# GpSimd order in a scan, routing split in attention, and stores moved to ScalarE's queue

**Profile.** One profiled execution on the slowest core, in us unless ns is written; L12 is line 12 of the kernel. 1 busy time (PEld: TensorE's weight loads), 2 busy tenths in 40 slices (PEclk: granted clock), 3 DMA queues, 4 the chain that ended last, 5 costly groups with the idle time before them and its releaser, 6 DMA issues.

```text
span 2768.1 us, 44089 instructions; the slowest of 8 cores (2735.1 to 2768.1 us)
## 1 busy us (share of the span) xinstructions
PE 1844.2 (67%) x13368; PEld 1118.3 (40%) x13368; DVE 1240.4 (45%) x2558; ACT 1089.1 (39%) x1955; POOL 798.2 (29%) x969
## 2 busy tenths in 40 slices
PE   1687787888687777777786468675166566656540
PEld 0343443444333333333343245553155455545530
DVE  0455565555757547637737036655521111111118
ACT  1565666666544543443453145342022111212213
POOL 3333333333121231241121232200244433334410
PEclk9888898999899989999899678777588877878875
DMA  8566565768322431342331673211749999999969
GB/s 184 115 121 134 124 155 121 148 134 224 123 107 78 139 133 71 119 141 77 115 114 62 195 160 107 84 54 46 151 91 184 184 182 187 186 184 180 186 205 313
DMA packets 140932, 388.84 MB, mean 140 GB/s; under 512 B 34839, under 2 KB 65943, under 8 KB 118816
## 3 DMA queue, kind: packets, MB, share of 16 engines
q0 software_dynamic: 74704, 165.80, 34.0%
q1 hardware_dynamic: 56784, 186.67, 20.5%
q10 hardware_dynamic: 9216, 33.56, 3.7%
HBM read 680.56 MB, written 87.03 MB: 277 GB/s over the span
## 4 chain that ended last, share of the span: by engine, by line
PE 30%; DMA 26%; DVE 19%; issue 13%; POOL 7%; ACT 3%; DVEq 1%; SPq 1%; ACTq 0%; POOLq 0%
PE bank L557 9%; DMA s_wring_<-w2r 7%; DVE s_cacc L1588 6%; PE bank L537 6%; DMA s_wring<-w2r 5%; PE bank L950 4%; DMA s_xt<-xseq 2%; DMA s_xTs<-xT_seq 2%; PE bank L832 2%; DMA s_yin<-x1s 2%; POOL s_xTb L2130 2%; DMA x1s<-s_x1o 2%; DMA s_wring<-yk 2%; DVE s_Cm L1606 1%; PE bank L964 1%
## 5 line engine op out<-in xcount | busy, mean ns | idle before, releaser
L557 PE MATMUL bank<-s_wsb,s_xTb 128*128 128x512 bf16 x1536 | 374.8, 399 | 36.8 <-DMA s_wsb<-wst 17.4
L1588 DVE SCALAR_TENSOR_TENSOR s_cacc<-s_pre,s_convw,s_cacc 128x512 f32<-128x512 f32 x480 | 360.3, 751 | 42.3 <-ACT s_cacc L1053 6.8
L2061 DVE TENSOR_TENSOR s_hgT<-bank,s_silu 128x512 bf16<-128x512 f32 x64 | 44.1, 691 | 517.6 <-PE bank L950 517.3
L950 PE MATMUL bank<-s_xbT,s_wring_ 128*128 128x128 bf16 x2304 | 162.7, 241 | 127.5 <-DMA s_wring_<-w2r 127.5
L557 PEld LDWEIGHTS bank<-s_wsb,s_xTb 128*128 128x128 bf16 x1536 | 150.2, 102 | 217.1 <-issue 89.3
L2130 POOL TENSOR_SCALAR s_xTb<-s_xTs,s_gmix 128x512 bf16<-128x512 f32 x128 | 200.3, 1566 | 95.9 <-DMA s_xTs<-xT_seq 95.3
L950 PEld LDWEIGHTS bank<-s_xbT,s_wring_ 128*128 128x128 bf16 x2304 | 158.0, 110 | 129.6 <-issue 129.6
L537 PE MATMUL bank<-s_xTb,s_Wk 128*128 128x512 bf16 x768 | 207.8, 420 | 2.3 <-ACT s_mnT L1186 2.3
L950 PE MATMUL bank<-s_xbT,s_wring 128*128 128x128 bf16 x1792 | 135.3, 250 | 109.0 <-DMA s_wring<-w2r 98.3
L1578 DVE TENSOR_TENSOR s_pre<-bank,s_rbc 128x512 f32<-128x512 f32 x160 | 110.1, 688 | 213.3 <-PE bank L537 203.5
L1053 ACT ACTIVATE s_cacc<-s_pre,s_convb,s_convw 128x512 f32<-128x512 f32 x160 | 129.8, 811 | 191.5 <-DVE s_pre L1578 191.2
(11 more groups left out here) (315 smaller groups left out, 3498.5 us busy)
## 6 DMA issues: line engine op xcount, KB each, us to landing
s_wsb<-wst SPq DMA_DIRECT2D x74, 1024.0 KB, 4.9
s_xt<-xseq ACTq DMA_DIRECT2D x64, 512.0 KB, 4.4
s_xTs<-xT_seq SPq DMA_DIRECT2D x128, 256.0 KB, 4.2
s_wring_<-w1r POOLq DMA_DIRECT2D x18, 1024.0 KB, 13.4
s_wring_<-w3r POOLq DMA_DIRECT2D x18, 1024.0 KB, 18.8
s_wring_<-w2r POOLq DMA_DIRECT2D x18, 1024.0 KB, 24.3
wst<-w_in POOLq DMA_DIRECT2D x16, 1024.0 KB, 14.0
s_wring<-yk SPq DMA_DIRECT2D x32, 512.0 KB, 14.4
```

The lines of the kernel that those rows point to most:

```text
L557: ins = pe.matmul(bk[:], lhsT=xin(s)[:, kc, c * 128:(c + 1) * 128], rhs=w[:, kc, off:off + 512], start=kc == 0, stop=kc == 7)
L950: ins = pe.matmul(banks[2 * (n % 2) + m][:, fc * 128:(fc + 1) * 128], lhsT=w[:, kc, fc * 128:(fc + 1) * 128], rhs=xbT[n % 2][:, kc, :], st ...
L1588: dve.scalar_tensor_tensor(out=cacc[n % 4][:], in0=pre[n % 4][:, j:j + 512], scalar=convw[:, ci, j:j + 1], in1=cacc[n % 4][:], op0=ALU.mul ...
L2061: dve.tensor_tensor(out=flat(hgT[n % 2]), in0=banks[2 * (n % 2) + 1][:], in1=slt[n % 2][:], op=ALU.mult).then_inc(hg_rdy, 1)
```

**Starting point.**

- median of 3 runs: 2758.7 us (2756.0 to 2765.4)
- the profiled execution, its time / its span: 2769.2 / 2768.1 us
- spans of the eight cores: 2735.1 to 2768.1 us, granted TensorE clock 0.840 to 0.850
- busy share of the span, slowest core: PE 67%, DVE 45%, ACT 39%, POOL 29%
- scan, mixer, attention (us from the start): 0 to about 700, to 1549, to 1958

**Task.**

```python
def reference(x, mem, ...):
    x = x + hybrid_mixer(rmsnorm(x, g_mix), ...)
    x = x + memory_cross_attention(rmsnorm(x, g_x), rmsnorm(mem, g_mem), ...)
    x = x + hierarchical_moe(rmsnorm(x, g_moe), ...)
    return rmsnorm(x, g_f)

def hybrid_mixer(xn, ...):
    qk, v, o, i_pre, f_pre, u, sv, gates = split(xn @ w_in)
    q, k = split(silu(causal_depthwise_conv(qk, conv_w, conv_b)))      # width 4: a tile needs 3 columns of the one before
    h = mlstm_chunkwise(q, k, v, i_pre, f_pre)                         # state (C, n, m) over chunks of 128
    y_a = rmsnorm(h) * sigmoid(o)
    y_b = gelu(u) * (tril(w_s) @ rmsnorm(gelu(sv)) + b_s)
    return (g_a * y_a + g_b * y_b) @ w_out

def hierarchical_moe(xn, ...):
    # top-1 of 4 groups, then top-2 of its 8 experts; tokens sorted by expert, SwiGLU per expert
```

**Change tried.** Three parts. In the scan, GpSimd's `scale_x` stands ahead of `halo_in`. In the mixer, the stores of the output are issued by ScalarE, one step behind the copy, and no longer by GpSimd. In the attention part, `route2` loses the two operations that read the counts (now `count_rows`, ahead of the copies `copy_x3T`), and comes behind `y_norm`; `one_hot`, `table_part` and `add_table` come a round later; `load_y(2r + 3)` is issued ahead of `store_x2`. Semaphores are merged and their counts follow.

```diff
 # scan, GpSimd
                     halo_out(n)
+                    scale_x(s + 2, i)
                     halo_in(n + 4)
-                    scale_x(s + 2, i)
 # mixer, ScalarE
+            def store(s, j):
+                g, c = j // 4, j % 4
+                u = 8 * (s - PS) + j
+                r0 = (4 * (s - PS) + c) * 128
+                act.wait_ge(out_ev, u + 1)
+                act.dma_start(out=x1s[r0:r0 + 128, g * 512:(g + 1) * 512], in_=x1o[u % 2][:]).then_inc(x1_st[u % 2], 16)
...
                         if 6 <= i < 14:
                             out_copy(s - 1, i - 6)
+                        if 7 <= i < 15:
+                            store(s - 1, i - 7)
...
             for j in range(8):
                 out_copy(NS - 1, j)
+                store(NS - 1, j)
+            for i in range(2):
+                act.wait_ge(x1_st[i], 16 * 16)
 # mixer, GpSimd (its store() had the same body)
                     halo_in(n + 4)
-                    if s > PS and 7 <= i < 15:
-                        store(s - 1, i - 7)
...
-            for j in range(8):
-                store(NS - 1, j)
-            for i in range(2):
-                pool.wait_ge(x1_st[i], 16 * 16)
 # attention, TensorE
-                if w >= 2 and w % 2 == 0:
+                if w >= 3 and w % 2:
                     table_part(w // 2 - 1)
 # attention, VectorE
+            def count_rows(b):
+                dve.wait_ge(cnt_ps, b + 1)
+                rstep_(dve.tensor_tensor(out=posb[:], in0=lb[:, 160:288].rearrange("p (a b) -> p a b", a=4),
+                                         in1=runcnt[:].unsqueeze(1).to_broadcast([128, 4, NE]), op=ALU.add))
+                dve.tensor_tensor(out=runcnt[:], in0=lb[:, 288:320], in1=runcnt[:], op=ALU.add).then_inc(tab_v, 1)
+                dve.wait_ge(tab_v, 2 * b + 1)
...
                 if w >= 2 and w % 2 == 0:
-                    route2(w // 2 - 1)
+                    count_rows(w // 2 - 1)
+                if w >= 3 and w % 2:
                     one_hot(w // 2 - 1)
                 if 0 <= w:
                     copy_x3T(2 * w)
                     copy_x3T(2 * w + 1)
-                    if w >= 2 and w % 2 == 0:
+                    if w >= 3 and w % 2:
                         add_table(w // 2 - 1)
                     y_norm(2 * w)
                     y_norm(2 * w + 1)
+                if w >= 2 and w % 2 == 0:
+                    route2(w // 2 - 1)
                 if w >= 1 and w % 2:
                     route1(w // 2)
             barrier(dve, 1)
+            count_rows(3)
             route2(3)
 # attention, SyncE
                     load_y(2 * r + 2)
+                    load_y(2 * r + 3)
                 w = r - 2
                 if w >= 0:
                     store_x2(w)
-                if r < 7:
-                    load_y(2 * r + 3)
-                if w >= 0:
                     store_xn3(2 * w)
```

More of the change, by code:

```diff
@@ L356, in build @@
             sem("o_ps"), sem("so_rdy"), sem("g_pre"), sem("g_sig"), sem("sv_ps"), sem("gmul"), sem("gelu_rdy"))
-        ssv_v, sv_sq, u_ps, den_v, h_sq, hr_a, rs_a = (
-            sem("ssv_v"), sem("sv_sq"), sem("u_ps"), sem("den_v"), sem("h_sq"), sem("hr_a"), sem("rs_a"))
+        ssv_v, sv_sq, u_ps, den_v, h_sq, nm_a = (
+            sem("ssv_v"), sem("sv_sq"), sem("u_ps"), sem("den_v"), sem("h_sq"), sem("nm_a"))
         out_ev, main_in, mem_a, nrm_a, smax_v, fnrm_v = (
@@ L362, in build @@
             sem("x2_rdy"), sem("nrm2_a"), sem("rstep"), sem("rexp"), sem("silu_rdy"), sem("ob_a"))
-        id_in, amax, hout, hin = (
-            sem("id_in"), sem("amax"), sem("hout"), sem("hin"))
+        amax, hout, hin = (
+            sem("amax"), sem("hout"), sem("hin"))
         qh_ev, yb_mix, y_in, xn3_v, dest_rdy, ob_v = (
             sem("qh_ev"), sem("yb_mix"), sem("y_in"), sem("xn3_v"), sem("dest_rdy"), sem("ob_v"))
-        gb_ps, wst_in, ga_ps, oneh, tab_ps, wx_in, xbT_ps = (
-            sem("gb_ps"), sem("wst_in"), sem("ga_ps"), sem("oneh"), sem("tab_ps"), sem("wx_in"), sem("xbT_ps"))
+        gb_ps, wst_in, ga_ps, oneh, tab_ps, wx_in = (
+            sem("gb_ps"), sem("wst_in"), sem("ga_ps"), sem("oneh"), sem("tab_ps"), sem("wx_in"))
         str_in = sems("str_in", NSB)
@@ L420, in build @@
         RT = {0: 0, 1: 0, 2: 0, 3: 0}
-        N_CONST = 7
+        N_CONST = 9
         N_SETUP = 9
@@ L852, in router @@
                 if c >= 4 and c % 4 == 0:
-                    pe.wait_ge(tab_v, c // 4)
+                    pe.wait_ge(tab_v, 2 * (c // 4) - 1)
+                if c in (6, 10, 14):
+                    pe.wait_ge(tab_v, 2 * (c // 4))
                 o = 36 * (c % 4)
@@ L870, in table_part @@
                 pe.wait_ge(oneh, b + 1)
-                if b:
-                    pe.wait_ge(tab_v, b)
+                pe.wait_ge(tab_v, 2 * b + 1 if b < 4 else b + 4)
                 for i in range(8):
@@ L937, in rows_T @@
                                        identity=identb[:])
-                ins.then_inc(xbT_ps, 1)
+                ins.then_inc(bT_ps, 1)
             def up(n):
@@ L961, in down @@
                     elif half:
-                        pe.wait_ge(tab_v, 8)
+                        pe.wait_ge(tab_v, 12)
                     for fc in range(4):
@@ L1131, in head_sq @@
                 if n == 0 and s > PS:
-                    act.wait_ge(hr_a, 2 * (s - PS))
+                    act.wait_ge(nm_a, 4 * (s - PS))
                 act.activation(out=junk[:, 512:768], in_=num_bank[:, 0:256], func=AF.Square, scale=den[:, 3:4],
@@ L1139, in sgu_norm @@
                 table(AF.Ln)
-                act.activation(out=rst[:], in_=ssv4[:], func=AF.Ln, scale=1.0 / D, bias=epsc[:, 0:1]).then_inc(rs_a, 1)
-                act.wait_ge(rs_a, 2 * m + 1)
+                act.activation(out=rst[:], in_=ssv4[:], func=AF.Ln, scale=1.0 / D, bias=epsc[:, 0:1]).then_inc(nm_a, 1)
+                act.wait_ge(nm_a, 4 * m + 1)
                 if m:
@@ L1144, in sgu_norm @@
                 table(AF.Exp)
-                act.activation(out=rsv[:], in_=rst[:], func=AF.Exp, scale=-0.5).then_inc(rs_a, 1)
+                act.activation(out=rsv[:], in_=rst[:], func=AF.Exp, scale=-0.5).then_inc(nm_a, 1)
             def head_norm(s):
@@ L1150, in head_norm @@
                 table(AF.Ln)
-                act.activation(out=hrt[:], in_=hss[:], func=AF.Ln, scale=1.0 / 256, bias=epsc[:, 0:1]).then_inc(hr_a, 1)
-                act.wait_ge(hr_a, 2 * m + 1)
+                act.activation(out=hrt[:], in_=hss[:], func=AF.Ln, scale=1.0 / 256, bias=epsc[:, 0:1]).then_inc(nm_a, 1)
+                act.wait_ge(nm_a, 4 * m + 3)
                 if m:
@@ L1155, in head_norm @@
                 table(AF.Exp)
-                act.activation(out=hr[:], in_=hrt[:], func=AF.Exp, scale=-0.5).then_inc(hr_a, 1)
+                act.activation(out=hr[:], in_=hrt[:], func=AF.Exp, scale=-0.5).then_inc(nm_a, 1)
             def copy_zT(s, c):
@@ L1399, in copy_rows @@
             def copy_rows(n):
-                act.wait_ge(xbT_ps, n + 1)
+                act.wait_ge(bT_ps, NCH + n + 1)
                 if n >= 2:
@@ L1440, in vector_program @@
         def vector_program():
-            dve.wait_ge(id_in, 32)
+            dve.wait_ge(const_in, 16 * N_CONST)
             dve.tensor_copy(out=identb[:], in_=identf[:]).then_inc(setup, 1)
@@ L1451, in vector_program @@
             dve.wait_ge(setup, N_SETUP)
-            dve.wait_ge(const_in, 16 * N_CONST)
             def norm_diag(s):
@@ L1670, in sgu_sum @@
                 if s > PS:
-                    dve.wait_ge(rs_a, 2 * (s - PS))
+                    dve.wait_ge(nm_a, 4 * (s - PS) - 2)
                 dve.tensor_reduce(out=ssv4[:], in_=ssv[:], axis=AX.X, op=ALU.add).then_inc(ssv_v, 1)
@@ L1675, in mix_weights @@
                 u = 4 * (s - PS) + c
-                dve.wait_ge(rs_a, 2 * (s - PS + 1))
+                dve.wait_ge(nm_a, 4 * (s - PS) + 2)
                 if u >= 2:
@@ L1696, in merge @@
                 m = s - PS
-                dve.wait_ge(hr_a, 2 * (m + 1))
+                dve.wait_ge(nm_a, 4 * m + 4)
                 dve.wait_ge(yb_mix, 8 * m + 2 * c + 2)
@@ L1908, in route2 @@
                                                     op0=ALU.is_equal, op1=ALU.mult))
[L1909 to L1912, removed]
                 for k in range(2):
@@ L1950, in add_table @@
                 else:
-                    dve.wait_ge(tab_v, b)
+                    dve.wait_ge(tab_v, 2 * b + 1 if b < 4 else b + 4)
                     dve.tensor_tensor(out=tab[:], in0=table_bank(b), in1=tab[:], op=ALU.add).then_inc(tab_v, 1)
             def make_indices(lo, hi):
-                dve.wait_ge(tab_v, 4 if lo == 0 else 8)
+                dve.wait_ge(tab_v, 8 if lo == 0 else 12)
                 sl = slice(lo, hi)
@@ L2150, in gate @@
                 pool.tensor_tensor(out=dst[:, c, sl], in0=dst[:, c, sl], in1=tt[j % 3][:], op=ALU.mult).then_inc(gmul, 1)
[L2152 to L2157, removed]
```

(4 more changed lines are left out.)

**Effect.** Change in run time: -3.9%.

| | before | after |
|---|---|---|
| median of 4 runs, us | 2761.2 (2756.0 to 2765.4) | 2651.0 (2644.8 to 2661.3) |
| ratio after / before | | 0.9606 (95% interval 0.9569 to 0.9643) |
| spans of the eight cores, profiled execution | 2735.1 to 2768.1 | 2587.8 to 2643.7 |
| granted TensorE clock of the cores | 0.840 to 0.850 | 0.862 to 0.871 |

A forecast was written before the change was run, and what follows sets the result against it. The prediction took TensorE as the scan's busiest engine, waiting almost only for scaled pieces, and DMA as the experts' bound. Scan 78, mixer 22 and attention 12 sum to 112 off 2758.7, or 2647 us, range 2608 to 2700.

The forecast's parts named there:

- TensorE's wait at the stage boundaries: Scan: `gates` waits 105.6 us over 11 boundaries for the last scaled piece, held in GpSimd's program behind `halo_in`.
- the second value unit's bank: Scan: the next limit once scaling comes earlier, letting the unit start 9.1 us earlier a boundary, 100 us over 11.
- denser loads: Scan: loads of the pieces and of x get denser, so 78 us is taken instead of 100.
- the same kind of wait in GpSimd's program: Mixer: GpSimd's store stood behind such a wait, so the two output buffers came free late; TensorE waited 31 us.
- the stores' earlier place: Mixer: ScalarE issues the store one step behind its copy; 22 of 31 us taken, as VectorE's taps limit some steps.
- TensorE's 43 us behind the routing: Attention: 43.0 us of waiting for copies; `route2` is moved, not shortened, so most is given back, leaving 12 us.
- the reordered load of the mixer's output: Attention part: the reordered load is off the path; no gain was counted for it.
- the experts keep their time: Expert part: bound by DMA, so its time stays the same.
- The way to slower: Scan: scaling waiting for its load delays halo copies and taps a microsecond or two in most steps, near 2775; slower 0.03.

**Why the prediction was right, and which term was off.**

The main cause of the measured 110 us is the order of two instructions of GpSimd in the scan. With only that order changed the kernel took 2702.2 us beside 2770.4 for the kernel before on the same chip, ratio 0.9751, some 69 of the 110: the scaling of x for a later stage no longer stands behind a halo copy that waits for VectorE's taps, and TensorE's wait for the scaled pieces fell from 98.9 to 10.6 us. The stores' earlier place in the mixer gives some 31 to 33 more, and the attention part some 13. Added up, the single changes give 115 us, and the whole change 110, ratio 0.9606 (0.9569 to 0.9643); the intervals of the single ratios reach 10 to 23 us to each side, so the 5 between mean nothing.

- **That TensorE's wait at the stage boundaries comes from the halo copy ahead of the scaling.** Right. With the order alone changed that wait fell from 98.9 to 10.6 us (means of the cores) and the scan got 67.8 us shorter. With only the last piece of each stage moved, the kernel got 52 us faster and the scan 59.2 us shorter.
- **That the next limit is the second value unit's bank, about 9.1 us earlier at each of 11 boundaries, and that denser loads take back some of 100 us, leaving 78.** Right for the first seven boundaries, some 9 us too much in all, and right only in part on what takes it back: the scan got 69.5 us shorter. On core 4 TensorE's matmuls of the gates, one group a stage, come every 38 to 41 us instead of 48 to 52 up to the seventh boundary, as forecast; in the last stages most of it is lost. The 10.6 us left at the scaled pieces apart, TensorE waits more for one load, that of the weights for the attention memory's keys and values (10.1 us against 2.8 over the scan, means of the cores), but more also for small operands of ScalarE (16.9 against 9.4) and VectorE (6.2, new), which are no loads; these are numbers of the run with the order alone. The DMA share of the last stages is 0.78, up from 0.69; no run shows that it is what makes the waits longer. That the scaling waits for its loads showed as well: GpSimd's wait for them rose from 23.4 to 74.4 us, mostly without TensorE behind it, as TensorE's own wait for the pieces was 10.6 us.
- **That the stores stood behind the same kind of wait in GpSimd's program.** Right. With the stores left on GpSimd but put ahead of that wait, the ratio was 0.9888, and with ScalarE issuing them 0.9879. The time from a copy's end to the issue of its store fell from 5.2 us to 2.9 and 2.5.
- **That the stores' earlier place is worth 22 us, of 31 us of TensorE's waits behind the output copies.** This is the term that missed: the mixer got 36.2 us shorter, 34.7 with the stores alone moved (31.9 and 30.4 against the mean of the five traces with the old mixer). TensorE's waits in it fell by 24.8 us, which is close to what was taken. What was left out is the clock behind the waits: after 2.96 us of waiting the next sixteen matmuls took 3.57 and 3.18 us for each eight where 1.89 is usual, at a granted clock of 0.50 in the first 5.6 us, and with the stores moved the granted clock of the stretches in which outputs are multiplied rose from 0.914 to 0.977. The Trainium skill, "TensorE: Matmul & The Clock Gate", section "Part 1: The HAM clock gate", says that the array's clock has two levels, 1.2 and 2.4 GHz, that the slow one is the default and that activity releases it. The trace agrees on the levels, with a granted clock of 1.00 before that wait and 0.50 behind it. For the scan the forecast did count this price, since its 9.1 us a boundary went from the start a unit could have had to the start it had, and so held the slow tile ahead of it.
- **That most of TensorE's 43 us behind the routing is given back in the next round, leaving 12.** Right. With the attention part alone changed, the wait for the copies behind the routing went from 43.3 to 1.9 us, those for the exponentials and for x2 rose by 21.0 and 7.1, and the kernel got 13 us faster (ratio 0.9952, 0.9914 to 0.9990). In the full change that part is 19.3 us shorter than in the trace of before, and 14.0 shorter than the mean of the five traces in which its code is the old one (391.4 to 401.8 us).
- **That the reordered load of the mixer's output is off the path.** Right: without its move the ratio is 0.9941, with it 0.9952, and the intervals lie over one another.
- **That the experts keep their time.** Right: 652.0 and 648.0 us, with the DMA engines nine tenths busy in both.
- **The way to slower, that a scaling which waits for its load holds back the halo copies and so the taps.** The wait behind the loads is there (74.4 us on GpSimd), but on no core did a tap of the scan wait for the copy in, and the evictions waited for the copy out only 2.6 us, against 2.4 before. The copy in serves a tile four steps ahead, which fits; no run with less slack was made.

That the sum, 112 us off, came within 2 us of the measured 110 is luck: two errors cancel. Against the runs of single changes the scan was 9 us too high (78 for 69) and the mixer 11 too low (22 for 33), while attention was near (12 for 13). The waits named in all three parts were the right ones; the sizes of two were not.

**What to carry to other kernels.**

In an engine that runs its program in order, find the instruction that waits longest and look at what stands behind it without needing it: here an eight times repeated piece of 1.6 us stood behind a wait for another engine, and moving one line was worth 2.5% of the kernel. Measure such a gain from the start of a unit of TensorE to the start of the same unit, not by the wait alone: the matmuls behind one wait of 2.96 us ran at half the clock and doubled its price to 5.9 us. Before a queue is blamed for a late transfer, issue it earlier from the same queue.

**What the runs showed of the hardware that was not expected.**

Where GpSimd's scaling now runs beside VectorE's taps, both can get longer. In the kernel before, every group of three taps between 120 and 380 us takes 2.44 to 2.48 us and every scaling 1.56 to 1.57, on all eight cores. In the kernel after, groups of 2.69, 2.85 and 3.26 us occur once or twice a stage, and scalings up to 2.15 us. How long the two overlap goes with it: over the scan of all eight cores, the 577 groups (with less than 0.15 us between their taps) that overlap scalings by at most 1.10 us keep their time (169 of them overlap by more than 0.5 us), and the 157 that overlap by 1.12 us or more all take longer. VectorE and GpSimd in one such place:

```profile
290.08 3.26 DVE L1600 SCALAR_TENSOR_TENSOR s_cacc<-s_pre,s_convw,s_cacc 128x512 f32<-128x512 f32 x3
290.50 0.78 POOL L2136 COPY s_halo<-s_pre 128x3 f32<-128x3 f32 x1
290.67 2.15 POOL L2149 TENSOR_SCALAR s_xTb<-s_xTs,s_gmix 128x512 bf16<-128x512 f32 x1
```

and in another, where they overlap with no loss:

```profile
273.52 1.57 POOL L2149 TENSOR_SCALAR s_xTb<-s_xTs,s_gmix 128x512 bf16<-128x512 f32 x1
...
274.25 2.45 DVE L1600 SCALAR_TENSOR_TENSOR s_cacc<-s_pre,s_convw,s_cacc 128x512 f32<-128x512 f32 x3
```

The Trainium skill, "SBUF — State Buffer", sections "Who interferes with whom" and "SBUF: two separate sides", says that a VectorE instruction with two SBUF inputs, as a tap is, contends with a GpSimd instruction that reads SBUF, and that the later one is blocked until the first is done. The trace agrees that they contend, but not that one always waits for the whole of the other: 2.45 us of taps and 1.57 us of scaling would take 4.02 us in a row, the first place took 3.26, and in the second the first tap (274.25 to 274.99) lies wholly inside the scaling (273.52 to 275.09) and shows no delay (spans on GpSimd are rough). The mean tap of the scan went from 751 to 781 ns, on 288 taps some 8 us of VectorE. VectorE was 47% busy over the whole kernel; what these 8 us cost TensorE, no run shows.
